# The first five out-projection tiles, with their norm and transposes, placed among the attention's last score chunks

## The edit

The five first tiles leave the MLP stage's list and enter the fused stage's, from step 265 of 288 on, as events of kind "mlp"; loads of their inputs ("ldA"), of the first two gate weights ("ldw"), and of the out-projection's weight and the norm's vectors ("wld") get places of their own there. The events of the MLP stage become functions that both lists call, and the eviction of a transpose becomes an event of its own ("Be"). Buffers that the tiles use are laid over parts of the attention that head pair 4 used last, and `wait_tail` waits for those. L moves one step later, M and the store of the mixed tile with it. The load of the MLP's last weight (`wfo_b`) stays behind `wait_fused`.

```diff
+TAIL = 265
+def tail_events():
+    ev = {}
+    def put(k, *what):
+        ev.setdefault(k, []).extend(what)
+    put(TAIL, ("tail", 0))
+    put(TAIL + 1, ("ldA", 0), ("ldA", 1))
+    for s in range(2, 5):
+        put(TAIL + 1 + 3 * s, ("ldA", s))
+    put(TAIL + 19, ("ldw", 0), ("ldw", 1))
+    for s in range(7):
+        g = TAIL + 4 + 3 * s
+        if s < 5:
+            put(g, ("mlp", ("A", (s, 0))))
+            put(g + 1, ("mlp", ("E", ("A", s, 0))), ("mlp", ("A", (s, 1))))
+            put(g + 2, ("mlp", ("E", ("A", s, 1))))
+            put(g + 3, ("mlp", ("S", ("A", s))))
+            put(g + 5, ("mlp", ("N", ("A", s))))
+            put(g + 6, ("mlp", ("C", s)))
+        if s >= 2:
+            put(g + 1, ("mlp", ("B", s - 2)))
+            put(g + 2, ("mlp", ("Be", s - 2)))
+    return ev
...
+                if x[0] == 15:
+                    later.append([2, ("wld", 0)])
...
-                say(("L", u))
-                later.append([1, ("M", u)])
+                later.extend([[1, ("L", u)], [2, ("M", u)]])
                 if s["h2"]:
-                    later.append([2, ("ms", u // 2)])
+                    later.append([3, ("ms", u // 2)])
...
+        for ev in tail.get(k, []):
+            say(ev)
...
-    for s in range(8):
-        if s < 5:
-            sch += out_tile(s) + [("S", ("A", s))]
-        if 1 <= s < 6:
-            sch += [("N", ("A", s - 1)), ("C", s - 1)]
-        if s >= 3:
-            sch += [("B", s - 3)]
...
+        def wait_tail(e):
+            e.wait_ge(b_cv, 16)
+            e.wait_ge(b_co, 16)
+            for s_ in l_cost:
+                e.wait_ge(s_, 16 * 8)
+            e.wait_ge(t_S, index[(4, 4, 1, 7)] + 1)
+            e.wait_ge(t_pv, pv_no[index[(4, 4, 1, 7)]])
...
         def pe_mlp(e):
-            wait_fused(e)
+            e.wait_ge(t_exp, NK)
+            e.wait_ge(t_fin, 96)
             for kind, j in sched:
...
+                elif kind == "ldA":
+                    e.wait_ge(l_mst[x // 4], 16 * 21)
+                    load_a(e, x)
+                elif kind == "ldw":
...
+                    load_wb(e, x)
...
         def pool_mlp(e):
             wait_fused(e)
             for c in range(NFC):
                 e.dma_start(out=wfo_b[:, c, :], in_=wfo_d.ap()[c * 128:(c + 1) * 128, :]).then_inc(l_wfo[c % 8], 16)
...
         def sp_mlp(e):
             wait_fused(e)
...
```

More of the change, by code:

```diff
@@ L155, in fused_schedule @@
     K = len(steps)
+    tail = tail_events()
     wfi = 0
@@ L339, in build @@
                 sgt = [sb(sa, "a_sg%d" % i, [128, 512], F32) for i in range(2)]
-            qt = [sb(su, "c_qt%d" % i, [128, S], BF16) for i in range(2)]
-            kt = [sb(su, "c_kt%d" % i, [128, S], BF16) for i in range(2)]
+            qt, kt, v16 = [], [], []
+            for i in range(2):
+                qt.append(sb(su, "c_qt%d" % i, [128, S], BF16))
+                kt.append(sb(su, "c_kt%d" % i, [128, S], BF16))
+                v16.append(sb(su, "c_vw%d" % i, [128, 2, 16, 192], BF16))
             v1 = sb(su, "c_v1", [128, 32, 192], BF16)
             v4 = sb(su, "c_v4", [128, 8, 4, 192], BF16)
-            v16 = [sb(su, "c_vw%d" % i, [128, 2, 16, 192], BF16) for i in range(2)]
             pt = [sb(su, "c_pt%d" % i, [128, 1024], BF16) for i in range(4)]
@@ L432, in build @@
         ln_no, ring = {}, {}
-        for kind, j in sched:
+        for kind, j in [x for k_, x in seq if k_ == "mlp"] + sched:
             if kind == "S":
@@ L622, in pe_fused @@
                     i.then_inc(t_pv, 1)
+                elif kind == "tail":
+                    wait_tail(e)
+                elif kind == "mlp":
+                    pe_mlp_ev(e, *x)
                 elif kind == "QK":
@@ L665, in wait_fused, with pe_mlp_ev @@
                 e.wait_ge(s_, 16 * 8)
+        def pe_mlp_ev(e, kind, j):
+            if kind in ("A", "B", "O"):
+                r = ring[(kind, j)]
+                if r < 2:
+                    e.wait_ge(b_n1, 16)
+                    e.wait_ge(b_var, 8)
+                if r >= 2:
+                    e.wait_ge(d_ev, r - 1)
+            if kind == "A":
+                j, half = j
+                e.wait_ge(l_mx[j % 3], 16 * (j // 3 + 1))
+                for c in range(8):
+                    if j == 0 and half == 0:
+                        e.wait_ge(l_wout[c], 16)
+                    i = e.matmul(bank(ring_bank(r)), lhsT=mx[j % 3][:, c, :], rhs=wout_b[:, c, half * 512:(half + 1) * 512],
+                                 start=(c == 0), stop=(c == 7))
+                i.then_inc(d_mf, 1)
+            elif kind == "B":
+                e.wait_ge(d_x1b, j + 1)
+                for dc in range(8):
+                    i = e.transpose(out=bank16(ring_bank(r), 1024)[:, dc * 128:(dc + 1) * 128],
+                                    in_=x1b[j % 2][:, dc * 128:(dc + 1) * 128], identity=ident[:])
+                i.then_inc(d_mf, 1)
+            elif kind == "G":
+                g, c = j
+                n = g * NFC + c
+                x1Ts, w = x1T[g % 3], wb[n % 3]
+                e.wait_ge(l_wb[n % 3], 16 * (n // 3 + 1))
+                if c == 0:
+                    e.wait_ge(d_ev, ring[("B", 4 * g + 3)] + 1)
+                    e.wait_ge(d_xh, xh_no.get((g, 0), 1))
+                    e.wait_ge(d_xh, xh_no[(g, 1)])
+                if n >= 2:
+                    e.wait_ge(d_e4, n - 1)
+                for dc in range(8):
+                    for half in range(2):
+                        i = e.matmul(bank(2 * (n % 2) + half, 258), lhsT=w[:, dc, 0:128],
+                                     rhs=x1Ts[:, dc, half * 256: half * 256 + 258], start=(dc == 0), stop=(dc == 7))
+                i.then_inc(d_hg, 1)
+                if n >= 2:
+                    e.wait_ge(d_e6, n - 1)
+                for dc in range(8):
+                    i = e.matmul(bank(4 + n % 2), lhsT=w[:, dc, 128:256], rhs=x1Ts[:, dc, 1:513], start=(dc == 0), stop=(dc == 7))
+                i.then_inc(d_hu, 1)
+            elif kind == "O":
+                tt, half = j
+                k = tt % 4
+                done = (tt // 4) * NFC
+                for c in range(NFC):
+                    if tt == 0 and half == 0 and c < 8:
+                        e.wait_ge(l_wfo[c], 16 * (3 if c < 6 else 2))
+                    if k == 0 and half == 0 and (c == 0 or c >= NFC - 2):
+                        e.wait_ge(d_e6, done + max(c + 1, NFC - 2))
+                    i = e.matmul(bank(ring_bank(r)), lhsT=aT[:, c, k * 128:(k + 1) * 128],
+                                 rhs=wfo_b[:, c, half * 512:(half + 1) * 512], start=(c == 0), stop=(c == NFC - 1))
+                i.then_inc(d_mf, 1)
@@ L724, in act_qk @@
+                pe_mlp_ev(e, kind, j)
         def act_qk(e, T):
@@ L792, in act_fused @@
                     e.activation(out=r_[num, :], in_=r_[num, :], func=AF.Exp, scale=-1.0).then_inc(t_rden, 1)
+                elif kind == "tail":
+                    wait_tail(e)
+                elif kind == "mlp":
+                    act_mlp_ev(e, *x)
                 elif kind == "qk":
@@ L828, in act_fused, with silu, act_mlp_ev @@
                     e.activation(out=c_, in_=c_, func=AF.Exp, scale=-1.0).then_inc(b_e, 1)
+        def silu(e, n):
+            e.wait_ge(d_e4, n + 1)
+            if n >= 2:
+                e.wait_ge(d_e6, n - 1)
+            e.activation(out=ss[n % 2][:], in_=tt_[n % 3][:].rearrange("p a b -> p (a b)"), func=AF.Silu).then_inc(d_e5, 1)
+        def act_mlp_ev(e, kind, j):
+            if kind == "S":
+                li = ln_no[j]
+                e.wait_ge(d_ev, ln_ev(j) + 1)
+                if li >= 4:
+                    e.wait_ge(d_st, 6 * (li - 3))
+                if li:
+                    e.wait_ge(d_ssq, li)
+                e.activation(out=junk[:], in_=yt[li % 4][:], func=AF.Square, accum_out=stt[li % 4][:, 2:3]).then_inc(d_ssq, 1)
+            elif kind == "C":
+                tt, li = j, ln_no[("A", j)]
+                e.wait_ge(d_n, 2 * li + 2)
+                if tt >= 2:
+                    e.wait_ge(d_mf, ring[("B", tt - 2)] + 1)
+                e.activation(out=x1b[tt % 2][:], in_=yt[li % 4][:], func=AF.Copy).then_inc(d_x1b, 1)
+            elif kind == "G":
+                g, c = j
+                n = g * NFC + c
+                e.wait_ge(d_hg, n + 1)
+                if n >= 3:
+                    e.wait_ge(d_e5, n - 2)
+                e.activation(out=tt_[n % 3][:], in_=AP(ps, (n % 2) * 1024 + 1, [[4096, 128], [512, 2], [1, 256]]), func=AF.Identity,
+                             scale=pp[:, 72 + c * 3 + 1: 72 + c * 3 + 2], bias=pp[:, 138 + c:139 + c]).then_inc(d_e2, 1)
+                if c:
+                    silu(e, n - 1)
+            elif kind == "F":
+                silu(e, j * NFC + NFC - 1)
@@ L1000, in dve_fused @@
                                     in1=rd[x // 2 % 2][num, :].rearrange("p (r m) -> p m r", r=16), op=ALU.mult).then_inc(t_fin, 1)
+                elif kind == "tail":
```

(150 more changed lines are left out.)

149 lines of the change are left out of this document (12 added, 137 removed).

## What the kernel has to compute

```python
def hybrid_mixer(x, positions, w_in, b_glu, conv_w, conv_b, conv_ln_g, conv_ln_b, w_out):
    proj = x @ w_in
    q, k, v, c_val, c_gate = jnp.split(proj, [...], axis=-1)
    ...
    for window, dilation in DILATION_PATTERNS:      # ((128, 1), (512, 4), (2048, 16))
        o, lse = dilated_band_attention(q, k, v, dilation, window // (2 * dilation))
    ...
    weights = jax.nn.softmax(jnp.stack(lses, axis=0), axis=0)
    attn = jnp.einsum("pbhs,pbhse->bshe", weights, jnp.stack(outs, axis=0))
    ...
    u = jax.nn.silu(layer_norm(depthwise_conv(u, conv_w, conv_b), conv_ln_g, conv_ln_b))
    return jnp.concatenate([attn, u], axis=-1) @ w_out

def conv_gated_mlp(x, w_ffn_in, ffn_conv_w, ffn_conv_b, w_ffn_out):
    gate, up = jnp.split(x @ w_ffn_in, [D_FF], axis=-1)     # D_FF = 2816
    gate = depthwise_conv(gate, ffn_conv_w, ffn_conv_b)
    return (jax.nn.silu(gate) * up) @ w_ffn_out

x = layer_norm(ALPHA * x + hybrid_mixer(...), ln1_g, ln1_b)
x = layer_norm(ALPHA * x + conv_gated_mlp(...), ln2_g, ln2_b)
```

## The kernel as it stood

| what | value |
|---|---|
| median of 3 runs | 2148.01 us (2144.44 to 2149.77) |
| the profiled execution | 2151.65 us, span 2149.8 us on its slowest core |
| spans of the eight cores | 2113.6 to 2149.8 us |
| TensorE busy | 1896.2 us (88%) |
| VectorE busy | 1156.6 us (54%) |
| ScalarE busy | 884.2 us (41%) |
| GpSimd busy | 423.0 us (20%) |

### One profiled run, no edit

The page is one execution under the profiler, slowest core; times in us unless marked ns, Lnnn a source line. Parts: engine busy times, 40 slices in busy tenths (PEclk is TensorE's granted clock), DMA queues, the critical chain, the costliest instruction groups (busy, mean ns, idle before and its releaser), DMA issues.

```text
span 2149.8 us, 43790 instructions; the slowest of 8 cores (2113.6 to 2149.8 us)
## 1 busy us (share of the span) xinstructions
PE 1896.2 (88%) x15082; PEld 1146.9 (53%) x15296; DVE 1156.6 (54%) x2089; ACT 884.2 (41%) x1341; POOL 423.0 (20%) x745
## 2 busy tenths in 40 slices
PE   6898898698998998872699999999999999999996
PEld 3555465365655555461365565555655555465562
DVE  4454465365655554461465664655647556465552
ACT  3342465365666776681232232332313323233230
POOL 9200402303123040502310212112121020210202
PEclk9999999799999999985799999999999999999998
DMA  9974885855837243427643553535535355353431
GB/s 191 212 221 144 188 198 136 114 182 127 198 93 114 68 65 117 75 48 152 183 158 128 186 181 103 183 129 180 172 118 181 129 177 177 123 177 109 154 140 59
DMA packets 240296, 311.25 MB, mean 145 GB/s; under 512 B 140752, under 2 KB 177744, under 8 KB 238416
## 3 DMA queue, kind: packets, MB, share of 16 engines
q1 hardware_dynamic: 170032, 249.70, 38.3%
q0 software_dynamic: 70048, 58.73, 14.4%
HBM read 261.19 MB, written 83.89 MB: 161 GB/s over the span
## 4 chain that ended last, share of the span: by engine, by line
PE 68%; DVE 9%; issue 9%; ACT 6%; DMA 5%; SPq 2%; POOL 1%; DVEq 0%; ACTq 0%; POOLq 0%
PE ps L719 14%; PE ps L702 10%; PE ps L708 10%; PE ps L485 7%; PE ps L580 5%; PE ps L680 5%; PE ps L637 4%; PE ps L492 3%; PE ps L620 2%; DVE d_tt L1082 2%; DVE d_y L1063 2%; DVE d_aT L1041 2%; ACT c_pt L782 2%; PE ps L604 1%; PE ps L616 1%
## 5 line engine op out<-in xcount | busy, mean ns | idle before, releaser
L708 PE MATMUL ps<-d_x1T,d_wb 128*128 128x512 bf16 x1332 | 326.1, 381 | 31.7 <-DVE d_aT L1041 27.1
L702 PE MATMUL ps<-d_x1T,d_wb 128*128 128x258 bf16 x2816 | 346.4, 274 | 1.3 <-POOL d_x1T L1207 1.3
L860 ACT ACTIVATE d_tt<-ps,s_pp 128x512 f32<-128x512 f32 x176 | 136.8, 777 | 501.4 <-PE ps L702 501.4
L702 PEld LDWEIGHTS ps<-d_x1T,d_wb 128*128 128x128 bf16 x2816 | 275.3, 98 | 73.3 <-issue 1.5
L719 PE MATMUL ps<-d_wfo_b,d_aT 128*128 128x512 bf16 x1379 | 303.5, 379 | 1.5
L1155 POOL TENSOR_TENSOR c_pw<-c_pw,s_m 128x768 bf16<-128x768 bf16 x72 | 119.9, 1680 | 679.2 <-ACT c_pw L782 679.0
L1082 DVE SCALAR_TENSOR_TENSOR d_tt<-ps,s_pp,d_tt 128x512 f32<-128x512 f32 x176 | 131.8, 749 | 194.9 <-ACT d_tt L860 194.9
L719 PEld LDWEIGHTS ps<-d_wfo_b,d_aT 128*128 128x128 bf16 x1408 | 137.8, 98 | 166.2
L708 PEld LDWEIGHTS ps<-d_x1T,d_wb 128*128 128x128 bf16 x1408 | 131.5, 98 | 172.0 <-issue 35.8
L992 DVE TENSOR_TENSOR c_pt<-c_pt,s_m 128x1024 bf16<-128x1024 bf16 (+1 forms) x192 | 128.1, 667 | 140.9 <-ACT c_pt L782 139.7
L580 PE MATMUL ps<-c_qt,c_kt 64*128 64x64 bf16 (+3 forms) x1992 | 172.3, 227 | 26.3 <-ACT c_pt L782 19.2
(11 more groups left out here) (130 smaller groups left out, 2496.7 us busy)
## 6 DMA issues: line engine op xcount, KB each, us to landing
d_wb<-wfis SPq DMA_DIRECT2D x176, 512.0 KB, 4.5
a_xf<-x SPq DMA_DIRECT2D x32, 512.0 KB, 6.1
p_xs<-xTd SPq DMA_DIRECT2D x64, 256.0 KB, 4.3
d_xr<-x SPq DMA_DIRECT2D x32, 512.0 KB, 6.2
x1d<-d_y POOLq DMA_DIRECT2D x32, 512.0 KB, 5.0
d_x1r<-x1d SPq DMA_DIRECT2D x32, 512.0 KB, 4.4
out<-d_y POOLq DMA_DIRECT2D x32, 512.0 KB, 4.1
wfis<-w_fi POOLq DMA_DIRECT2D x44, 256.0 KB, 7.6
```

The lines of the kernel that those rows point to most:

```text
L702: i = e.matmul(bank(2 * (n % 2) + half, 258), lhsT=w[:, dc, 0:128], rhs=x1Ts[:, dc, half * 256: half * 256 + 258], start=(dc == 0), stop=( ...
L708: i = e.matmul(bank(4 + n % 2), lhsT=w[:, dc, 128:256], rhs=x1Ts[:, dc, 1:513], start=(dc == 0), stop=(dc == 7))
L860: e.activation(out=tt_[n % 3][:], in_=AP(ps, (n % 2) * 1024 + 1, [[4096, 128], [512, 2], [1, 256]]), func=AF.Identity, scale=pp[:, 72 + c ...
```

## On the chip

Run time went down by 2.9%.

The changed kernel takes 2087.1 us, median of its four runs, against 2147.77 us before on the same chip: 0.9706 of it, 95% interval 0.9675 to 0.9738, some 63 us less by that ratio. Any kernel has now and then a slow run, in which the cores of a die or of both show a lower granted clock than usual (one of the four here, 2271.68 us), and the ratios and intervals leave such runs out. The profiled execution took 2078.94 us; its slowest core has a span of 2077.4 us.

A forecast was written before the change was run, and what follows sets the result against it. It took transfers to fill the seam, with every DMA queue full, and TensorE and ScalarE to be nearly full in the tail. Sum: 2148 - 86.5 + 4 + 15 + 23, about 2103 us; predicted 2102, range 2078 to 2124.

The forecast's parts named there:

- the seam between attention and MLP: Between the attention's last product and the first gate matmul: 86.5 us, filled by transfers, goes; about 4 us is left.
- the later logarithm "worth nothing on balance": In the attention's steps: taking the logarithm one step later was put at zero gain on balance.
- the tail, 15 us expected: Attention's last chunks: five tiles add 20 us of TensorE, 11 of ScalarE, against 8 us of slack; 15 us longer.
- transfers beside the last weight's burst, 23 us expected: First gate chunks: 22 weight loads beside mixed tile 5 and third gate weight; TensorE waits 23 us in all.
- The way to the other side: In-order engines hold up attention work: tail grows 50 us, weight contention costs 45, ending at 2160 us; slower given 0.04.

## Review

### Why the prediction was right

The forecast was 2102 us with a range of 2078 to 2124; measured were 2087.1 us against 2147.77. The main cause of the gain is that the seam is gone, the stretch between attention and MLP in which TensorE had five tiles and otherwise waited: it gave 76.9 us, of which the stretches around it took 32.0 back. The second is the later logarithm with 18.7 us. The direction and this cause held. One step was wrong and two terms were mis-sized, and the number came out nearer than the steps deserve. In what follows the tail is the attention's last 23 of 288 score chunks, where the five tiles now stand; the first gate group runs from ScalarE's first pass on a gate chunk to the first output product; the burst is the 22 loads of the MLP's last weight, which GpSimd issues together when the attention ends.

- **The main cause held: the seam between attention and MLP.** The forecast read 86.5 us there in which TensorE has five tiles to do and mostly waits for transfers, and expected about 4 us of it to be left. On the profiled cores, TensorE's gap between the attention's last product and the first gate product went from 86.5 to 3.2 us; as the median of eight cores, the time from ScalarE's last exponential of the scores to its first pass on a gate chunk fell from 91.4 to 14.5 us. That is 76.9 us against the 82.5 expected. The core that the forecast read had a longer seam than the median one (94.3 us), and the attention's last product now ends 7.6 us after the start of the last exponential, where it was 4.1. With the tiles moved and the logarithm left where it was, the stretch is 14.5 us as well, and the kernel takes 0.983 of the time before (0.9812 to 0.9847). Transfers were about half of the seam: TensorE waited 45.6 us for mixed tiles, and from 1033 to 1061 us the chain ran mostly through the last tiles' products, residual, statistics, norm and transpose. The Trainium skill, Perfetto Trace Analysis, section Optimization Strategy, says that where the most-contended engine changes over a kernel, performance may be improved by interleaving those regimes. The trace agrees here: the tail was held by TensorE and ScalarE (16.70 and 16.55 of 20 us busy), the seam's first half by the DMA engines (share 1.04), and joining them gave 77 us for 32 given back around it.
- **The wrong step: the later logarithm "worth nothing on balance".** The change also makes ScalarE take the logarithm of the denominators, with the product and store behind it, one step later. By itself this made the kernel before 0.9913 of its time (0.9896 to 0.9931), 19 us, all of them between chunk 0 and chunk 264 (696.6 to 676.5 us); with the tiles moved, the tail is 5 us shorter with it than without. The forecast gave no reason for its zero. It read only the tail, where ScalarE mostly waits 0.55 us at a logarithm and where the step later is indeed worth nothing (45.9 and 46.7 us without the tiles). Among the projections the same wait was up to 5.9 us, because TensorE's list has a projection ahead of the value products, and ScalarE works off its list in order: 127.3 us in 74 waits on one core before, none after. Only a part of that wait was time. On that core the stretch fell by 31 us, as the median of eight by 20; the rest came back as waits for scores and projections, or had never been on the path.
- **Mis-sized: the tail, 15 us expected.** It grew from 45.9 to 64.4 us, 18.5. TensorE's 20 us for the tiles less the slack of 8 makes 12; the 3 us on top had no source. Nor was the reason shown: with seven eighths of the tiles' products left out the tail is 61.7 us (at a lower granted clock, 0.70 against 0.87 on the cores read, and with TensorE idle for 12 of 61 us), with the norm's passes cut to 64 of 1024 columns 61.8. More than one chain fits the same stretch, and how it divides stays open.
- **Mis-sized: transfers beside the last weight's burst, 23 us expected.** The first gate group grew by 13.5 us, from 95.9 to 109.4. The forecast put the wait at mixed tile 5; that one was issued just ahead of the burst and came in time. Tile 6, whose load was issued behind gate weights waiting for free buffers and into the burst, took 21.6 us to land and held TensorE 8.9 us. With mixed tiles 5 to 7 loaded ahead of the burst the group takes 98.4 us and the kernel 0.965 of the time before, against 0.9706. So a mixed tile's load issued into the burst is what cost 11 of the 13.5 us, and a general lack of bandwidth isn't, since the same burst was on its way in both. What stands behind such a load in SyncE's list is late with it: gate weights of 512 KB landed in 8.8 to 10.4 us when issued ahead of tile 6, beside the burst, and in 19.5 to 23.6 us behind it. With the burst spread unevenly over eleven gate chunks the late load was mostly tile 7's, and nothing was gained (0.9713).
- The way to the other side, a tail longer by 50 us and a contention of 45, to 2160 us, did not come: 18.5 and 13.5 us were measured.

The sum, with what was measured in each stretch: 76.9 + 18.7 - 18.5 - 13.5 = 63.6 us less, beside a ratio that says 63. The forecast's own terms come to 2103.5 us, 44.5 less. Its seam was too large by 5.6 us and its tail too small by 3.5, its burst too large by 9.5, and the 18.7 us of the logarithm were missing. That errors of both signs left the number 15 us off is in part luck; without the logarithm's gain the kernel takes 2110 us, which is in the range too.

### What to carry to other kernels

A seam between two stages in which one engine idles on loads, statistics and buffers is worth nearly its full length when the next stage's first tiles are fed into the last steps of the stage ahead, even where that tail has little slack: 77 us gained for 32 paid. Where each engine runs one list in order, ask for each engine's waits over the whole loop, not in its cleanest stretch: an evacuation placed in the step of its own producer costs what other work stands ahead of that producer, and one step of distance took 19 us off here. After a merge, look for the load that now meets a burst, and issue it ahead of the burst: that gave 11 us in the first gate group, while an uneven spreading of the burst only moved the collision.

### What the runs showed of the hardware

- One load of 256 KB in pieces of 256 bytes (a mixed tile), issued while 22 casting loads of GpSimd's queue were on their way, took 20.3 to 22.5 us to land on the eight cores, and 6.0 to 8.6 us issued ahead of them. Gate weights, twice the bytes in pieces of 4096 bytes, took 8.8 to 10.4 us beside the same 22 loads when SyncE issued them ahead of the mixed tile, and 19.5 to 23.6 us when it issued them behind it. That the small pieces are the reason is not shown: no run changed the pieces alone. The Trainium skill, DMA: Bandwidth & Descriptors, section Issuing engines are not separate DMA queues, says that transfers run on the same 16 DMA engines and interleave, whichever engine started them; the trace agrees, with a DMA share of 0.99 to 1.07 from 990 to 1030 us, while both queues were at work.
- With seven eighths of the tiles' products taken out of the tail, TensorE's granted clock in that stretch was 0.69 to 0.74 on the eight cores, where it was 0.83 to 0.87 with them. Leaving out 15 us of products made TensorE only 8 us less busy and the stretch under 3 us shorter. An experiment that removes TensorE's work has to be read with the granted clock beside it.
